# Two fused decoder layers on one core: earlier weight splits, regrouped scores, another order of matmul series, and products of constants in three waits

**Profile.** How to read it: one execution, slowest core, us unless ns; L and a number is a source line. 1 busy time by engine, 2 the same in 40 slices (tenths; PEclk the granted TensorE clock), 3 DMA queues, 4 the chain that set the end, 5 groups by cost and what they waited for, 6 DMA issues and landing times.

```text
span 1436.6 us, 23016 instructions
## 1 busy us (share of the span) xinstructions
PE 1414.4 (98%) x8922; PEld 1270.8 (88%) x8922; DVE 925.4 (64%) x1337; ACT 741.1 (52%) x1007; POOL 78.9 (5%) x101
## 2 busy tenths in 40 slices
PE   7999999999999999999999999999999999999998
PEld 7999999999978888899888888888889999888886
DVE  5555787675566665677666566666667478666656
ACT  6556663343455445558554445544454258554454
POOL 2000010000020000020210000200000000200000
PEclk9999999999999999999999999999999999999999
DMA  8444431265545555461465554755555400455552
GB/s 328 163 152 147 154 140 60 89 212 185 177 152 195 180 193 187 147 220 60 163 256 200 178 197 151 264 175 179 201 176 178 145 31 2 177 210 184 189 190 88
DMA packets 34630, 239.67 MB, mean 167 GB/s; under 512 B 3898, under 2 KB 4042, under 8 KB 6656
## 3 DMA queue, kind: packets, MB, share of 16 engines
q1 hardware_dynamic: 32832, 231.50, 46.3%
q0 software_dynamic: 1440, 6.67, 1.4%
q10 hardware_dynamic: 288, 0.52, 0.1%
HBM read 237.07 MB, written 1.08 MB: 166 GB/s over the span
## 4 chain that ended last, share of the span: by engine, by line
PE 95%; DVE 2%; ACT 1%; issue 1%; DMA 0%; POOL 0%; SPq 0%; POOLq 0%; ACTq 0%; DVEq 0%
PE ps L693 22%; PE ps L664 16%; PE ps L666 16%; PE ps L665 16%; PE ps L696 11%; PE ps L915 3%; PE ps L938 2%; PE ps L925 1%; PE ps L1201 1%; PE ps L2691 1%; PE ps L2699 1%; PE ps L606 1%; PE ps L2703 1%; PE ps L2864 1%; PE ps L1195 0%
## 5 line engine op out<-in xcount | busy, mean ns | idle before, releaser
L390 DVE TENSOR_TENSOR low<-raw,high 128x2048 fp32r<-128x2048 f32 (+2 forms) x198 | 448.7, 2269 | 206.1 <-ACT high L384 203.6
L384 ACT ACTIVATE high<-raw 128x2048 fp32r<-128x2048 f32 (+2 forms) x198 | 373.8, 1889 | 42.8 <-PE ps L666 39.9
L693 PE MATMUL ps<-nt,high 128*128 128x512 f32 x1344 | 336.9, 392 | 0.0
L693 PEld LDWEIGHTS ps<-nt,high 128*128 128x128 f32 x1344 | 244.2, 189 | 47.8 <-issue 0.9
L696 PEld LDWEIGHTS ps<-nt,low 128*128 128x128 f32 x1344 | 183.4, 190 | 13.3
L664 PE MATMUL ps<-nt,high 128*128 128x256 f32 x656 | 187.2, 285 | 2.5 <-DVE low L390 1.9
L696 PE MATMUL ps<-nt,low 128*128 128x256 f32 x1344 | 187.3, 282 | 0.0
L665 PE MATMUL ps<-nt,high 128*128 128x256 f32 x656 | 185.6, 283 | 0.0
L666 PE MATMUL ps<-nt,low 128*128 128x256 f32 x656 | 185.5, 283 | 0.0
L664 PEld LDWEIGHTS ps<-nt,high 128*128 128x128 f32 x656 | 125.8, 192 | 3.0 <-DVE low L390 2.1
L665 PE MATMUL ps<-low,hth 128*128 128x512 f32 x320 | 126.4, 395 | 0.0
(11 more groups left out here) (394 smaller groups left out, 2193.1 us busy)
## 6 DMA issues: line engine op xcount, KB each, us to landing
raw<-in_stream SPq DMA_DIRECT2D x216, 1024.0 KB, 4.9
late<-in_w POOLq DMA_DIRECT2D x1, 2048.0 KB, 9.6
scr<-bias_by_distance POOLq DMA_DIRECT2D x1, 2048.0 KB, 12.4
scr<-in_mem SPq DMA_DIRECT2D x2, 512.0 KB, 5.0
raw<-in_stream SPq DMA_DIRECT2D x4, 256.0 KB, 7.2
x<-in_x SPq DMA_DIRECT2D x1, 1024.0 KB, 12.5
row<-in_row SPq DMA_DIRECT2D x1, 588.0 KB, 14.0
con<-in_con SPq DMA_DIRECT2D x1, 577.0 KB, 12.9
```

Of the source, the lines that this page charges most:

```text
L384: nc.scalar.activation(high[t % SLOTS][:, 0:n], raw[t % SLOTS][:, 0:n], ACT.Copy).then_inc(w_high, 1)
L390: nc.vector.tensor_tensor(low[t % SLOTS][:, 0:n], raw[t % SLOTS][:, 0:n], high[t % SLOTS][:, 0:n].bitcast(F32), ALU.subtract).then_inc(w_l ...
L693: nc.tensor.matmul(r3(bank, 2), wt[0][:, k, col:col + P], nt[:, :, k, :], start=k == 0, stop=False, skip_group_check=True)
```

**Starting point.**

| | before |
|---|---|
| time, median of 3 runs | 1440.67 us (1440.6 to 1442.13) |
| the profiled execution | 1438.45 us |
| its span | 1436.6 us |
| TensorE busy | 1414.4 us, 98% |
| VectorE busy | 925.4 us, 64% |
| ScalarE busy | 741.1 us, 52% |
| GpSimd busy | 78.9 us, 5% |
| the chain that ended last, on TensorE | 95% |
| idle time of TensorE before the first product of the stream (waits for transfers and the first rest) | 5.2 us, 0.5 us and 1.9 us |

**Task.**

```
def swiglu(x, w_gate, w_up, w_down):
    return (jax.nn.silu(x @ w_gate) * (x @ w_up)) @ w_down      # 1024 -> 2816 -> 1024, four times

def compress_blocks(x, blk_idx, pos_emb, w1, w2):               # keys and values of the sparse mixer
    blocks = x[:, blk_idx] + pos_emb[None, None, :, None, :]
    flat = jnp.moveaxis(blocks, 3, 2).reshape(B, n_cmp, x.shape[2], L * x.shape[3])
    return jax.nn.gelu(flat @ w1) @ w2
...
# scores of the queries against the compressed keys, softmax over them, values of them
```

**Modification.**

1. At the end of a block that another part follows, the low weights of that part's second tile are computed in two halves, one between updates of x, the other between the rests, instead of whole behind the rests. The wait of VectorE for the root's diagonal moves to where the first result of the sparse mixer is read, and TensorE spreads that root before the tile "nvc" instead of in its middle.
2. The scores against the compressed keys come in four groups, within the first half of the tile "nvs", and their exponentials stand before the reading of its values.
3. In gate and up tiles both wide series come first, then both narrow ones.
4. TensorE multiplies constants (their results are not used) in three places: four products of zeros before the first turn and two behind it, and, around the wait for x after the first mixer layer, three and one. The zeros are written first on GpSimd.

```diff
--- before.py
+++ after.py
@@ -390,6 +390,16 @@
             nc.vector.tensor_tensor(low[t % SLOTS][:, 0:n], raw[t % SLOTS][:, 0:n],
                                     high[t % SLOTS][:, 0:n].bitcast(F32), ALU.subtract).then_inc(w_low, 1)
 
+        def split_low_half(dve, t, half):
+
+            if half == 0:
+                dve.wait_ge(w_high, t + 1)
+            c = slice(TW // 2 * half, TW // 2 * half + TW // 2)
+            ins = nc.vector.tensor_tensor(low[t % SLOTS][:, c], raw[t % SLOTS][:, c], high[t % SLOTS][:, c].bitcast(F32),
+                                          ALU.subtract)
+            if half:
+                ins.then_inc(w_low, 1)
+
         def plain_free(name):
 
             return UNIT[name] // 2
@@ -687,14 +697,16 @@
                                      [a[:, k0 + k, :] for a in act_], k == 0, k == ks - 1)
             return last
 
-        def by_feature_wide(bank, wt, col):
-
-            for k in range(KC):
-                nc.tensor.matmul(r3(bank, 2), wt[0][:, k, col:col + P], nt[:, :, k, :], start=k == 0, stop=False,
-                                 skip_group_check=True)
-            for k in range(KC):
-                last = nc.tensor.matmul(bank[:, S:2 * S], wt[1][:, k, col:col + P], nth[:, k, :], start=False,
-                                        stop=k == KC - 1, skip_group_check=True)
+        def by_feature_wide(banks, wt):
+
+            for j, bank in enumerate(banks):
+                for k in range(KC):
+                    nc.tensor.matmul(r3(bank, 2), wt[0][:, k, P * j:P * j + P], nt[:, :, k, :], start=k == 0, stop=False,
+                                     skip_group_check=True)
+            for j, bank in enumerate(banks):
+                for k in range(KC):
+                    last = nc.tensor.matmul(bank[:, S:2 * S], wt[1][:, k, P * j:P * j + P], nth[:, k, :], start=False,
+                                            stop=k == KC - 1, skip_group_check=True)
             return last
 
         def by_token(out_, wt, col, n, act_, ks, t, k0=0, pe=None, after=None):
@@ -1221,17 +1233,13 @@
 
                 weights_here(pe, t, i)
                 pe.wait_ge(ff_gsum, val(c, by(i, 1)))
-                for j in range(2):
-                    last = by_feature_wide(ps[4 + j], slot(t, KC, CW), P * j)
-                last.then_inc(w_used, 1)
+                by_feature_wide(ps[4:6], slot(t, KC, CW)).then_inc(w_used, 1)
 
             def up(t, c, i=None):
                 weights_here(pe, t, i)
                 if c > 0:
                     pe.wait_ge(ff_usum, val(c, by(i, 1)))
-                for j in range(2):
-                    last = by_feature_wide(ps[6 + j], slot(t, KC, CW), P * j)
-                last.then_inc(w_used, 1)
+                by_feature_wide(ps[6:8], slot(t, KC, CW)).then_inc(w_used, 1)
 
             def down(t, c, i=None, first=False):
                 weights_here(pe, t, i)
@@ -1434,16 +1442,18 @@
             split_low(dve, te + 4)
             for q in range(3):
                 update(q)
+                if follow and q == 1:
+                    split_low_half(dve, tb + 3 * FT + 1, 0)
                 if q in tail:
                     tail[q]()
             if follow:
                 dve_late_turn(dve, follow, range(0, 2))
             update(3)
             if follow:
-                dve_late_turn(dve, follow, range(2, KC))
-            if follow == "mx1":
-                dve.wait_ge(late_diag, TT * (SPREAD.index("mx1") + 1))
-            if tb + 3 * FT + 1 < NT:
+                dve_late_turn(dve, follow, range(2, 4))
+                split_low_half(dve, tb + 3 * FT + 1, 1)
+                dve_late_turn(dve, follow, range(4, KC))
+            if not follow and tb + 3 * FT + 1 < NT:
                 split_low(dve, tb + 3 * FT + 1)
 
 
@@ -1680,9 +1690,9 @@
         def _(pool):
 
             ch = Chain(pool, "pool_chain")
+            nc.gpsimd.memset(sw["k"], 0.0).then_inc(zeroed, 1)
             ch.mark(nc.gpsimd.memset(power, -0.5))
             ch.link(nc.gpsimd.memset(one_col, 1.0))
-            nc.gpsimd.memset(sw["k"], 0.0).then_inc(zeroed, 1)
             pool.wait_ge(ident_here, 16)
             pool_late_root(pool, ch, "mem")
             pool_norm(pool, ch, "pre")
@@ -2012,13 +2022,13 @@
                 nc.scalar.activation(n_hid[m][:, 0:NSA_G * NCMP], ps[1][:, P * m:P * m + NSA_G * NCMP],
                                      ACT.Gelu_apprx_tanh, bias=n_pos[:, m:m + 1]).then_inc(ns_hc, 1)
             act_step(act, "nvs")
-            act_token_values("nvs", ns["vs"])
-            act_step(act, "nkw")
             for t in range(TT):
                 act.wait_ge(ns_cm, t + 1)
                 k = min(NCMP, (P * t + P - CMP_L) // CMP_ST + 1)
                 nc.scalar.activation(sc[:, t, :, 0:k], sc[:, t, :, 0:k], ACT.Exp, scale=NSA_D ** -0.5)\
                     .then_inc(ns_ce, 1)
+            act_token_values("nvs", ns["vs"])
+            act_step(act, "nkw")
 
             def act_vw():
                 act_token_values("nvw", ns["vw"])
@@ -2409,6 +2419,8 @@
 
             for m, name in enumerate(("nkc", "nvc")):
 
+                if name == "nkc":
+                    dve.wait_ge(late_diag, TT * (SPREAD.index("mx1") + 1))
                 dve_step(dve, name)
                 src = r3(read_bank(dve, name), 2)
                 root_row_here(dve, "mx1")
@@ -2531,6 +2543,12 @@
 
         @block.tensor
         def _(pe):
+            def pe_idle_products(w, a, n):
+                for _ in range(n):
+                    nc.tensor.matmul(ps[6][:, 0:S], w, a, start=True, stop=True)
+
+            zeroed_here(pe, "sw_k")
+            pe_idle_products(sw["k"][:, 0:P], sw["k"][:, 256:512], 4)
             pe.wait_ge(ident_here, 16)
             for t in range(TT):
                 pe.wait_ge(mem_here[t], 16)
@@ -2540,6 +2558,7 @@
                         last = nc.tensor.transpose(ps[b][:, at:at + P], norm_src["mem"][:, t, P * c:P * c + P], ident)
                     if t == TT - 1:
                         last.then_inc(turned, 1)
+            pe_idle_products(sw["k"][:, 0:P], sw["k"][:, 256:512], 2)
             w, out_ = slot(0, KC, CW), ps[bank_of("mk0")]
             for k in range(KC):
                 if k % 2 == 0:
@@ -2770,7 +2789,10 @@
             pe_out(pe, 3, 1, range(4)).then_inc(w_used, 1)
             pe_late_turn(pe, "f0", 0, range(4), 0)
             pe_late_turn(pe, "f0", 0, range(4, KC), 1)
+            wait_bank(pe, "out2")
+            pe_idle_products(ident, causal, 3)
             pe_late_turn(pe, "f0", 1, range(4), 2)
+            pe_idle_products(ident, causal, 1)
             pe_ffn(pe, 0, "mx0")
             pe_first_feature(pe, "mlain0", "mx0")
             pe_plain(pe, "mlain1", "F")
@@ -2844,9 +2866,8 @@
             pe_ffn(pe, 2, "mx1")
 
             pe_first_feature(pe, "nkc", "mx1")
-            pe_half(pe, "nvc", "F", 0)
             pe_late_root(pe, "mx1")
-            pe_half(pe, "nvc", "F", 1)
+            pe_plain(pe, "nvc", "F")
             for name in ("nq0", "ng", "nq1", "nq2", "nq3"):
                 pe_plain(pe, name, "N" if name == "ng" else "F")
             pe.wait_ge(ns_gate, 1)
@@ -2879,7 +2900,6 @@
             weights_here(pe, TILE["nvs"])
             pe.wait_ge(bank_done[UNIT["nvs"] % 2], plain_free("nvs"))
             w = slot(TILE["nvs"], KC, CW)
-            scored = 0
             for n in range(TT * KC):
                 t, k = divmod(n, KC)
                 last = split_product(ps[bank_of("nvs")][:, CW * t:CW * t + CW], [a[:, k, P * t:P * t + P] for a in NT_],
@@ -2888,14 +2908,14 @@
                     last.then_inc(w_used, 1)
                 if n == 1:
                     pe.wait_ge(ns_kcd, 1)
-                while scored < NSA_H // 2 * TT * n // (TT * KC - 1):
+                for scored in range(4 * (n // 2), 4 * (n // 2) + 4) if n in (1, 3, 5, 7) else ():
                     tt, c = divmod(scored, NSA_H // 2)
                     at = 256 * tt + 32 * c
                     last = nc.tensor.matmul(r3(ps[7][:, at:at + 32], 2)[:, :, 0:NCMP],
                                             ns["q"][:, S * c + P * tt:S * c + P * tt + P],
                                             kc2[:, c // (NSA_R // 2)], start=True, stop=True)
-                    scored += 1
-            last.then_inc(ns_cs, 1)
+                if n == 7:
+                    last.then_inc(ns_cs, 1)
             pe_half(pe, "nkw", "F", 0)
             for t in range(TT):
                 pe.wait_ge(ns_ce, t + 1)
```

**After the run.** New time over old: 0.9952, so close to no change.

| | before | after |
|---|---|---|
| time, median of 6 runs each | 1441.2 us (1439.17 to 1442.58) | 1434.11 us (1433.56 to 1435.32) |
| ratio after to before | | 0.9952, 95% interval 0.9939 to 0.9965 |
| the profiled execution | 1438.45 us | 1435.32 us |
| its span | 1436.6 us | 1433.5 us |
| TensorE busy | 1414.4 us, 98% | 1416.7 us, 99% |

The kernel is 7.1 us faster. What the traces show place by place is therefore one part of the story; why executions differ is the other.

A forecast was written before the change was run, and what follows sets the result against it. TensorE, busy 98% of the span, was taken as the bound. Terms 1.9 + 1.0 + 1.2 + 1.6 + 0.5 = 6.2 us, less a few tenths for overruns, gave 1440.7 - 5.9 = 1434.8 us, range 1431.8 to 1438.0 us.

The forecast's parts named there:

- Weights: Block end before the compressed-key stage: low weight half split earlier, in VectorE gaps, removes TensorE's wait, 1.9 us; other block ends gain nothing.
- Scores: Scores against compressed keys: exponentials started inside the same tile remove the wait for them, 1.0 us.
- Warm start: Kernel start: products of zeros bring about 15 early half-speed products to full speed, 1.3 us, counted as 1.2 us.
- Clock around the wait for x: Around the 1.8 us wait for x: filling it avoids the clock's fall, counted 1.6 us; the wait itself stays.
- Order of series: Wide series behind wide in 84 tiles: at most 2.5 us, counted 0.5 us since adjacent narrow series may take some back.
- The rival that would have made the kernel slower: Series joints cost 0.12 us more in each of 84 tiles: 10 us lost, about 1445 us; chance of slower 0.02.

**Why the prediction was right in its sum and wrong in its parts.**

The prediction was 1434.8 us, the measured median 1434.1 us. The direction and the size were right. Of its five terms one was wrong (the scores), one came only in small part in the trace (the start), one has the right price but no shown cause (the products around the wait for x), and two were too small (weights, order). That they add up to the measured time is in good part luck.

**The main cause** is the halved weight split at the end of the third block. Alone it took 4.7 us off the median (1436.4 against 1441.1 us), of 7.1 us for the whole change. It has two parts. The trace shows 3.0 us at its place: the wait of 1.9 us, a second of 0.6 us right behind the same tile, and about half a microsecond of restarts. TensorE's products for the root moved ahead of the tile in the same edit, and the two were not tried apart. The second wait stood in the list of before, further down:

```profile
PE ps L664 <- DVE scr L2419: 0.6, 1, 0.6
```

The rest is TensorE's clock. Of 51 executions of the kernel before 32 had a mean granted clock of 0.996 or less (median 1441.5 us) and 19 one of 0.997 or more (median 1439.6 us); with the split alone all six had 0.997 or more (median 1436.4 us). At like clock that is 3.2 us, and the rest is that the lower clock did not come. With the weights as late as ever and only the wait filled with products of constants, the kernel took 1439.4 us, 1.8 us less, with nine of 12 executions at the higher clock. That the clock is lost behind this very wait is what three of five profiles show; for the executions without a profile it is argued.

**Weights, counted 1.9 us.** The mechanism was right and the size too small. The prediction took the one wait that the list of waits names; it left out the wait of 0.6 us behind it, and the clock. In the profile of before the clock was 1.00 behind the wait, and so nothing in that page warned of it. Of the five traces of kernels that have this wait unfilled, three show the clock fall behind it, at a cost of 1.5 to 1.7 us by the starts of the work (those with the series order alone, the products around x alone, and the scores alone); that of before and that with the products at the start alone do not.

**Scores, counted 1.0 us.** This step failed. The wait of 1.0 us went, and TensorE then waited 1.3 us for a VectorE copy that a 2.3 us weight split had pushed back. With the scores alone the kernel took 1441.4 us against 1441.1 us. The prediction looked at who released the wait, not at what the next engine in the row had to do first.

**Warm start, counted 1.2 us.** This step failed as it was put: the warmed turns did not keep the stream's first products at full speed, and where these were fast, another engine set the pace. In the profile of the kernel after, the turns ran at full speed (eight in 1.09 us instead of 1.97 us), but then TensorE had nothing to do for 2.9 us, the granted clock from 10 to 14 us was 0.69, and 13 products of the stream still took 0.21 us, as many as before. With the start's products alone a late transfer left no such gap, the clock was back by 12 us, and all but the first product took 0.12 us; but TensorE then waited 1.0 us for the low weights of the second tile. Both profiles are only 0.1 us shorter from the first product to the end of the layer than that of before. That one had a short slow stretch: in the five other profiles without zeros the same piece took 0.15 to 1.2 us longer than before. The median with the zeros alone was 1.7 us lower (0.1 to 2.7 us), by more executions at the higher mean clock (7 of 11 against 19 of 51) and not by faster ones among them (1439.4 against 1439.6 us); whether that is the zeros' doing is open. The Trainium skill ("TensorE: Matmul & The Clock Gate", Part 1) says that the half rate is the default state, that activity releases it, and that how many products run slow varies from run to run. The traces agree with all three: 0.21 us for the first products, 0.12 us after 15 us, and 13 slow products in the profile of before, but 26 in that of the series order alone.

**Clock around the wait for x, counted 1.6 us.** The price was right, but two things were wrong with the step. First, it took the fall as given: in the profile of the kernel after the clock held and the first up tile started 1.57 us sooner against the turn in front of it, but it was just as much sooner (1.56 to 1.57 us) in three profiles of kernels without any products there, in which the clock held by itself. It fell in three of six profiles without the products and in neither of the two with them, so that the products keep it is not shown. Second, 0.7 us of the gain was lost two tiles further on, where TensorE now waits for the root's diagonal from GpSimd (0.6 us). Its chain starts from x, which came no sooner, and three of GpSimd's steps on one or two columns took 2.1 to 2.3 us each there. The third took only 0.19 us in the kernel before: now VectorE's next weight split starts sooner (425.9 instead of 426.6 us) and stands beside it. Alone this part gave 0.75 us in the median, which can't be told from nothing.

**Order of series, counted 0.5 us of at most 2.5 us.** Right in sign, three times too small. The four feed-forward blocks are 0.28 to 0.40 us shorter each in the kernel after, and 1.55 us together with the order alone, where the median fell by 2.1 us. The narrow series in a row took back less than was feared: a tile went from 5.58 to 5.56 us, which over 84 tiles is the 1.55 us. The rival that would have made the kernel slower, 0.12 us more in each of 84 tiles, did not come: no block got longer.

The prediction's sum held because two terms that were too small (weights, order) stood against two that came to little or nothing in the traces (start, scores) and one that was half lost and may not be the change's (x). That is luck. By the runs of single parts the sum is 4.7 + 2.1 + 0.75 + 1.7 - 0.3 = 9.0 us against 7.1 us together. The intervals, each about 1 us or more to either side, cover that difference. That falls of the clock move from one place to the next could make it too, and is not shown.

**What to carry to other kernels.**

On an engine that is busy for 98% of the time, look for the few waits of one to two microseconds, and ask of each what stands behind it as well: a second wait on the same engine, and the clock. Before a wait is removed, follow the in-order list of every engine between it and the next product; if a long operation (here a 2.3 us weight split) stands in that list, the wait only moves. Long preparatory operations are best cut in halves and laid into gaps that the trace shows as idle. One profile shows one execution: where its time lies under the median, the trace may be missing a loss that most executions have. Before a place is credited with the clock, look at it in every profile of a kernel without the change, and compare the executions that had the same mean clock.

**What the runs showed of the hardware.**

- **The same wait costs the clock in one execution and not in another.** Behind the same 1.9 us without products (the wait for late weights), the stretch after it ran at a granted clock of 1.00 in two traces, and at 0.50 for 2 us and 0.65 to 0.89 beside it in three. The wait for x was followed by 0.50 in the kernel before (TensorE 1.4 of 4 us busy from 412 to 416 us) and by 1.00 from 416 to 422 us in the kernel with only the weight split (1.7 of 4 us) and in the one with only the wait for late weights filled (1.4 of 4 us), though none of them has products of constants there.
- **A stretch that is called busy can still cost the clock.** The page gives TensorE as busy for all of 620 to 630 us. Behind 20 products of one column each, 2.1 us, the clock fell to 0.66 to 0.68 from 625 to 630 us in four traces: those of the kernel after, of the weight split alone, of the filled wait and of the scores alone. It did not fall there in the traces of before, of the order alone, and of the two kernels with only the products around x or only those at the start. In seven of the eight traces the clock fell behind the wait for x or here, and not at both; the one with only the products around x lost it at neither. Whether a fall that is avoided at one place makes the next likelier was not tried.
- **The clock column says 1.00 before the first fall that was recorded.** In the kernel before, products at 0.21 us stand in a stretch from 11 to 14 us with a clock of 1.00. Their spacing tells the lower level, the column does not.
- **The start of the stream differs from execution to execution by the landing of one transfer.** The first tile of weights took 6.61 to 7.98 us to land in the eight traces, and the first product of the stream started 4.5 us behind it in each, at 11.15 to 12.52 us.
- **The same small operations on GpSimd took 0.2 us or 2.1 us, by whether long splits of VectorE ran beside them.** Behind the second block, in the six kernels with whole splits there (the kernel before has two, 4.48 us from 897.11 us), two of GpSimd's steps took 2.08 to 2.09 us and 2.48 us; in the two kernels with halved splits, which come earlier, they took 0.20 and 0.55 us. GpSimd's instructions are the same in all eight. Around 420 us, where whole splits stand in all of them, it had two steps of 2.1 to 2.3 us in all eight traces. Behind the second block no wait of TensorE followed from the long steps; behind the wait for x one of 0.6 us did. The timelines of GpSimd, before and after:

```profile
897.36 2.08 POOL L539 TENSOR_SCALAR small<-small 128x1 f32<-128x1 f32 x1 [2.09 <-ACT xs L532]
899.52 2.48 POOL L541 TENSOR_TENSOR small<-small 128x1 f32<-128x1 f32 x1
```

```profile
897.59 0.20 POOL L549 TENSOR_SCALAR small<-small 128x1 f32<-128x1 f32 x1 [2.10 <-ACT xs L542]
897.87 0.55 POOL L551 TENSOR_TENSOR small<-small 128x1 f32<-128x1 f32 x1
```
